# FFN norms and the end norm of an encoder step: the inverse root on 128x136 values in four quadrants

### What does this kernel compute?

```python
def rmsnorm(x, g):
    xf = x.astype(F32)
    y = xf * lax.rsqrt(jnp.mean(xf * xf, axis=-1, keepdims=True) + EPS)
    return (y * g.astype(F32)).astype(x.dtype)

def half_ffn(x, g, w_gu, w_down):
    gate, up = jnp.split(rmsnorm(x, g) @ w_gu, 2, axis=-1)   # hidden width 2816
    return x + FFN_RESIDUAL * ((jax.nn.silu(gate) * up) @ w_down)
...
for l in range(DEPTH):
    x = half_ffn(x, ffn1_norm[l], ...)
    x = token_mix(x, ..., mix_norm[l], ...)
    x = half_ffn(x, ffn2_norm[l], ...)
y = rmsnorm(x, final_norm)
```

### What does the change do?

The sum over partitions is made in four quarters of 136 tokens: quarter q goes to partitions 32q to 32q+31 of one bank, so that one 128x136 tile holds all 544 sums. Root and reciprocal work on that tile. Four more matmuls (spread), with one column of the identity matrix, broadcast, as the stationary operand, bring each quarter back to all 128 partitions, and ScalarE copies the 128x544 result from PSUM to rstd. In a feed-forward block the reciprocal moves up in VectorE's list, ahead of the low part of S1 of pair 2; the spread stands in TensorE's list behind p5 of pair 2, and VectorE waits for ScalarE's copy where it took the reciprocal. In the first block the root moves to the front of open_cycles. TensorE's pairs 1 and 2 stand outside its loop in every opening phase, and not only in the first. At the end the spread is made twice, into two pairs of banks: VectorE multiplies from one, ScalarE copies the other into rstd for GpSimd. The norm of the token mix is as it was.

```diff
@@ -69,6 +69,7 @@
 OUT_HI_ORDER = (0, 1, 2, 4, 5, 6, 3, 7)
 OUT_LO_ORDER = (0, 1, 2, 4, 3, 5, 6, 7)
 FIRST_PIECE = 3
+QUARTER = T // 4
 
 
 def phase_job(p, j):
@@ -544,6 +545,16 @@
             q = j % PAIRS
             return banks[:, 2 * q:2 * q + 2, 0:width]
 
+        root_q = rstd[:, 0:QUARTER]
+
+        def quarter_bank(q):
+
+            return banks[SAMPLE * q:SAMPLE * (q + 1), 2 * SUM_PAIR, 0:QUARTER]
+
+        def spread_place(pair_of, q):
+
+            return banks[:, 2 * pair_of + q // 2, (q % 2) * QUARTER:(q % 2 + 1) * QUARTER]
+
         def halves(ap):
             return ap.rearrange("p (a b) -> p a b", a=2)
 
@@ -580,11 +591,11 @@
         x_loaded = [sem(f"x_loaded{k}") for k in range(KD)]
         const_loaded, eps_set = sem("const_loaded"), sem("eps_set")
         gain_loaded = sem("gain_loaded")
-        rstd_copied = sem("rstd_copied")
         xg_hi_set, xg_set = sem("xg_hi_set"), sem("xg_set")
         sq_one, sq_sum = sem("sq_one"), sem("sq_sum")
         norm_summed = sem("norm_summed")
         rms_set, rstd_set = sem("rms_set"), sem("rstd_set")
+        inverse_set, spread_done = sem("inverse_set"), sem("spread_done")
         sums_made, s3_made = sem("sums_made"), sem("s3_made")
         s1_copied, p5_copied, u2_copied = sem("s1_copied"), sem("p5_copied"), sem("u2_copied")
         c11_read, c12_read, c21_read, c22_read = sem("c11_read"), sem("c12_read"), sem("c21_read"), sem("c22_read")
@@ -635,7 +646,7 @@
         TABLES = 7 * 16
 
         PL = {zq_hi_set: 1, zq_set: KQ, uq_hi_set: BH, uq_set: BH, output_done: KD // 2, lo_split: UNITS, hi_split: UNITS, chunk_used: UNITS, result_read: JOBS, xg_hi_set: 3 * KD,
-              xg_set: 3 * KD, sq_one: 3 * (KD - 1), sq_sum: 3 * KD, norm_summed: NORMS, rms_set: NORMS, rstd_set: NORMS,
+              xg_set: 3 * KD, sq_one: 3 * (KD - 1), sq_sum: 3 * KD, norm_summed: NORMS, rms_set: NORMS, rstd_set: NORMS, inverse_set: NORMS - 1, spread_done: NORMS - 1,
               gate_silu: PAIR_COUNT, h_hi_set: PAIR_COUNT, down_scaled: 2 * PHASES * KD, h_set: PAIR_COUNT,
               sums_made: 3 * (PAIR_COUNT - 2), s3_made: PAIR_COUNT - 2, parked_read: 2, parked_scaled: 2, parked_silu: 2,
               parked_made: 2, parked_hi_set: 2, parked_set: 2, s1_copied: PAIR_COUNT, p5_copied: PAIR_COUNT, u2_copied: PAIR_COUNT, c11_read: PAIR_COUNT,
@@ -720,8 +731,15 @@
             def root(l, k):
 
                 act.wait_ge(norm_summed, nth(norm_summed, l, k + 1))
-                nc.scalar.activation(halves(rstd[:, :]), pair(3 if k == N_WIN else SUM_PAIR), ACT.Sqrt, bias=epsb[:, 0:1],
-                                     scale=1.0 / D).then_inc(rms_set, 1)
+                if k == N_WIN:
+                    nc.scalar.activation(halves(rstd[:, :]), pair(3), ACT.Sqrt, bias=epsb[:, 0:1], scale=1.0 / D).then_inc(rms_set, 1)
+                else:
+                    nc.scalar.activation(root_q, banks[:, 2 * SUM_PAIR, 0:QUARTER], ACT.Sqrt, bias=epsb[:, 0:1], scale=1.0 / D).then_inc(rms_set, 1)
+
+            def copy_rstd(l, p):
+
+                act.wait_ge(spread_done, nth(spread_done, l, p // PHASES + 1))
+                nc.scalar.activation(halves(rstd[:, :]), pair(SUM_PAIR), ACT.Copy).then_inc(rstd_set, 1)
 
             def gained_hi(m, column):
                 nc.scalar.activation(xg_hi[:, m, :], x[:, m, :], ACT.Copy, scale=column).then_inc(xg_hi_set, 1)
@@ -799,13 +817,14 @@
 
             def open_cycles(l, p):
 
+                if opens_all(l, p):
+                    root(l, N_UP1)
                 make_hi(l, ("up", p, 2, "S2"))
                 copy_s1(l, p, 2, 0)
                 make_hi(l, ("up", p, 2, "S4"))
                 make_hi(l, ("up", p, 2, "S3"))
-                if opens_all(l, p):
-                    root(l, N_UP1)
                 copy_p5(l, p, 2, 0)
+                copy_rstd(l, p)
                 make_hi(l, ("up", p, 3, "A11"))
                 make_hi(l, ("up", p, 2, "A22"))
                 silu(l, p, 1, 0)
@@ -1147,9 +1166,9 @@
 
 
             act.wait_ge(norm_summed, DEPTH * NORMS + 1)
-            nc.scalar.activation(halves(rstd[:, :]), pair(0), ACT.Sqrt, bias=epsb[:, 0:1], scale=1.0 / D).then_inc(rms_set, 1)
-            act.wait_ge(rstd_set, DEPTH * NORMS + 1)
-            nc.scalar.activation(pair(1), halves(rstd[:, :]), ACT.Copy).then_inc(rstd_copied, 1)
+            nc.scalar.activation(root_q, banks[:, 2 * SUM_PAIR, 0:QUARTER], ACT.Sqrt, bias=epsb[:, 0:1], scale=1.0 / D).then_inc(rms_set, 1)
+            act.wait_ge(spread_done, DEPTH * PL[spread_done] + 2)
+            nc.scalar.activation(halves(rstd[:, :]), pair(3), ACT.Copy).then_inc(rstd_set, 1)
             for m in range(0, KD, 2):
                 act.wait_ge(y_set[m], 1)
                 act.dma_start(y_out[:, m, :], x[:, m, :]).then_inc(y_stored, 16)
@@ -1262,6 +1281,11 @@
                 nc.vector.scalar_tensor_tensor(xg_lo[:, m, :], x[:, m, :], column, xg_hi[:, m, :].bitcast(f32),
                                                ALU.mult, ALU.subtract).then_inc(xg_set, 1)
 
+            def reciprocal_quarters(l, p):
+                which = p // PHASES
+                dve.wait_ge(rms_set, nth(rms_set, l, (N_UP2 if which else N_UP1) + 1))
+                nc.vector.reciprocal(root_q, root_q).then_inc(inverse_set, 1)
+
             def reciprocal_root(l, k):
                 dve.wait_ge(rms_set, nth(rms_set, l, k + 1))
                 nc.vector.reciprocal(rstd[:, :], rstd[:, :]).then_inc(rstd_set, 1)
@@ -1419,6 +1443,7 @@
                 read_c11(l, p, 1, 0)
                 make_lo(l, ("up", p, 1, "A22"))
                 make_lo(l, ("up", p, 2, "A12"))
+                reciprocal_quarters(l, p)
                 make_lo(l, ("up", p, 2, "S1"))
                 third_sum(l, p, 2)
                 up_cycle(l, p, 1, first_norm=N_UP2 if p else N_UP1)
@@ -1484,7 +1509,8 @@
                 if n + 1 < PAIR_N:
                     make_lo(l, ("up", p, n + 1, "S4"), i)
                 if first_norm is not None:
-                    reciprocal_root(l, first_norm)
+                    alone(dve)
+                    dve.wait_ge(rstd_set, nth(rstd_set, l, first_norm + 1))
                     scale_c11(l, p, n, i)
                     scale_c12(l, p, n, i)
                 if n + 1 == PAIR_N and opens(p):
@@ -1719,15 +1745,12 @@
                 ffn(l, 1)
 
             dve.wait_ge(rms_set, DEPTH * NORMS + 1)
-            nc.vector.reciprocal(rstd[:, :], rstd[:, :]).then_inc(rstd_set, 1)
-            dve.wait_ge(rstd_set, DEPTH * NORMS + 1)
+            nc.vector.reciprocal(root_q, root_q).then_inc(inverse_set, 1)
+            dve.wait_ge(spread_done, DEPTH * PL[spread_done] + 1)
             for m in range(KD):
                 if m not in LATE_Y:
                     dve.wait_ge(y_gained, ORDER.index(m) + 1)
-                    factor = halves(rstd[:, :]) if m == 0 else pair(1)
-                    if m == 1:
-                        dve.wait_ge(rstd_copied, 1)
-                    nc.vector.tensor_tensor(halves(x[:, m, :]), halves(x[:, m, :]), factor, ALU.mult).then_inc(y_set[m], 1)
+                    nc.vector.tensor_tensor(halves(x[:, m, :]), halves(x[:, m, :]), pair(1), ALU.mult).then_inc(y_set[m], 1)
 
 
         @block.tensor
@@ -1857,7 +1880,16 @@
             def sum_of_squares(l, norm):
 
                 pe.wait_ge(sq_sum, nth(sq_sum, l, norm * KD))
-                sum_of(sqacc, SUM_PAIR).then_inc(norm_summed, 1)
+                for q in range(4):
+                    done = mm(quarter_bank(q), ones[:, 0:SAMPLE], sqacc[:, q * QUARTER:(q + 1) * QUARTER], start=True, stop=True)
+                done.then_inc(norm_summed, 1)
+
+            def spread(count, pair_of):
+
+                pe.wait_ge(inverse_set, count)
+                for q in range(4):
+                    done = mm(spread_place(pair_of, q), ident[:, SAMPLE * q:SAMPLE * q + 1].to_broadcast([P, P]), root_q, start=True, stop=True)
+                done.then_inc(spread_done, 1)
 
             def add_squares(l, tiles):
 
@@ -1865,11 +1897,10 @@
                 for j in tiles:
                     pe.wait_ge(sq_one, j + 1)
                     acc = SQUARES[j % len(SQUARES)]
-                    for half, done in ((0, None), (1, norm_summed if j == KD - 1 else sq_sum)):
-                        added = mm(banks[:, 2 * SUM_PAIR + half, 0:HALF], ones, acc[:, half * HALF:(half + 1) * HALF],
+                    for q in range(4):
+                        added = mm(quarter_bank(q), ones[:, 0:SAMPLE], acc[:, q * QUARTER:(q + 1) * QUARTER],
                                    start=j == 0, stop=j == KD - 1, skip_group_check=True)
-                        if done is not None:
-                            added.then_inc(done, 1)
+                    added.then_inc(norm_summed if j == KD - 1 else sq_sum, 1)
 
             def up_open(l, p):
 
@@ -1891,8 +1922,8 @@
                 p6(l, p, 1, ready=(t2_set, lambda k: t_count(which, k)))
                 if opens_all(l, p):
```

(24 more changed lines are left out.)

### Where does the old version spend its time?

The page is one execution under the profiler, slowest core; times in us unless marked ns, Lnnn a source line. Parts: engine busy times, 40 slices in busy tenths (PEclk is TensorE's granted clock), DMA queues, the critical chain, the costliest instruction groups (busy, mean ns, idle before and its releaser), DMA issues. The chain is left out here.

```text
span 2086.7 us, 42589 instructions
## 1 busy us (share of the span) xinstructions
PE 2027.3 (97%) x15834; PEld 1935.9 (93%) x15834; DVE 1474.1 (71%) x2559; ACT 975.6 (47%) x2046; POOL 567.4 (27%) x473
## 2 busy tenths in 40 slices
PE   7999999999999899999999999999999999999997
PEld 7999999997679899999989999999966789999997
DVE  7984996454756995697789659855456589848963
ACT  6551554324654653354455325533246455515542
POOL 2320440212333440232134024213033333203411
PEclk9999999999999999999999999999999999999998
DMA  3233224432001224223322422335310012332231
GB/s 140 101 132 110 92 97 155 149 136 94 1 22 37 83 100 165 72 101 128 115 81 101 152 72 101 136 117 202 109 37 6 27 41 101 131 122 92 101 142 64
DMA packets 58869, 206.88 MB, mean 99 GB/s; under 512 B 6808, under 2 KB 8728, under 8 KB 58200
## 3 DMA queue, kind: packets, MB, share of 16 engines
q1 hardware_dynamic: 51840, 186.80, 24.7%
q10 hardware_dynamic: 6884, 18.10, 2.3%
HBM read 198.06 MB, written 7.41 MB: 98 GB/s over the span
## 5 line engine op out<-in xcount | busy, mean ns | idle before, releaser
L1259 DVE SCALAR_TENSOR_TENSOR w_lo<-raw,w_hi 128x512 fp32r<-128x512 f32 (+2 forms) x306 | 338.8, 1111 | 181.7 <-ACT w_hi L718 181.0
L718 ACT ACTIVATE w_hi<-raw 128x512 fp32r<-128x512 f32 (+2 forms) x306 | 222.9, 733 | 291.1 <-PE banks L1744 258.4
L1768 PE MATMUL banks<-xg_hi,w_hi 128*128 128x272 f32 x1008 | 292.1, 290 | 15.0 <-DVE w_lo L1259 10.7
L1185 POOL TENSOR_TENSOR w_sum<-raw 128x512 f32<-128x512 f32 x84 | 119.4, 1421 | 668.2 <-PE banks L1768 359.7
L1768 PE MATMUL banks<-xg_hi,w_lo 128*128 128x272 f32 x1008 | 292.6, 290 | 0.0
L1768 PE MATMUL banks<-xg_lo,w_hi 128*128 128x272 f32 x1008 | 290.9, 289 | 0.0
L1768 PEld LDWEIGHTS banks<-xg_hi,w_hi 128*128 128x128 f32 x1008 | 190.4, 189 | 17.7 <-DVE w_lo L1259 15.2
L1768 PE MATMUL banks<-t_hi,v_hi 128*128 128x272 f32 x672 | 194.8, 290 | 6.2 <-DVE up L1443 3.6
L1768 PE MATMUL banks<-t_hi,w_hi 128*128 128x272 f32 x672 | 194.8, 290 | 1.5 <-DVE t_lo L1288 1.5
L1768 PE MATMUL banks<-t_hi,w_lo 128*128 128x272 f32 x672 | 195.2, 290 | 0.0
L1768 PE MATMUL banks<-t_lo,w_hi 128*128 128x272 f32 x672 | 194.3, 289 | 0.0
(11 more groups left out here) (233 smaller groups left out, 5337.2 us busy)
## 6 DMA issues: line engine op xcount, KB each, us to landing
raw<-w_stream SPq DMA_DIRECT2D x352, 512.0 KB, 3.6
mla_quv<-w_mla ACTq DMA_DIRECT2D x2, 2048.0 KB, 13.0
bias<-bias_in ACTq DMA_DIRECT2D x2, 1698.5 KB, 7.9
x<-x_in ACTq DMA_DIRECT2D x4, 272.0 KB, 7.1
x<-x_in SPq DMA_DIRECT2D x4, 272.0 KB, 7.7
av_out<-vt ACTq DMA_DIRECT2D x2, 544.0 KB, 2.8
ak_out<-ak ACTq DMA_DIRECT2D x2, 544.0 KB, 4.2
ckv_out<-ckv ACTq DMA_DIRECT2D x2, 544.0 KB, 3.4
```

Of the source, the lines that this page charges most:

```text
L718: nc.scalar.activation(hi, from_, ACT.Copy).then_inc(hi_split, 1)
L1185: done = nc.gpsimd.tensor_tensor(total, a21, a22, ALU.add)
L1259: nc.vector.scalar_tensor_tensor(lo, from_, 1.0, hi.bitcast(f32), ALU.mult, ALU.subtract).then_inc(lo_split, 1)
L1768: done = mm(banks[:, bank, 0:HALF], w[:, wk], v[k], start=fresh and k == 0 and step == 0, stop=k == KD // 2 - 1 and step == 2, skip_group_ ...
```

### How fast was the old version?

| | |
|---|---|
| time, median of 3 runs (lowest to highest) | 2091.43 us (2089.35 to 2092.0) |
| the profiled execution's own time | 2088.55 us |
| its span in the trace | 2086.7 us |
| mean granted TensorE clock | 0.996 |
| TensorE matmul busy | 2027.3 us, 97% |
| VectorE busy | 1474.1 us, 71% |
| ScalarE busy | 975.6 us, 47% |
| GpSimd busy | 567.4 us, 27% |

### What was predicted before the run?

TensorE, 97% busy, was taken to bound the kernel. Gains of 0.2 us over the four norms and 0.7 at the end made 0.9 us less, 2090.5 us, range 2087.3 to 2093.5.

### What happened to the run time?

The edit hardly moved the run time (-0.39%).

| | before | after |
|---|---|---|
| median of 5 runs | 2089.76 us (2089.35 to 2092.0) | 2081.59 us (2080.15 to 2084.09) |
| ratio, 95% interval | | 0.9961 (0.995 to 0.9971) |
| profiled execution, its span | 2088.55, 2086.7 us | 2084.09, 2082.3 us |
| mean granted clock of that execution | 0.996 | 0.992 |
| TensorE matmul, VectorE busy | 2027.3, 1474.1 us | 2029.8, 1463.7 us |

The changed kernel is 8.2 us faster; from the interval, 6 to 10 us. The profiled execution of the changed kernel is the longest of its five, with the lowest clock, and that of the kernel before is 1.2 us under its median, so the two traces differ by 4.4 us only.

A forecast was written before the change was run, and what follows sets the result against it.

The forecast's parts named there:

- TensorE is pushed back 1.0 us and gets 1.4 back: At feed-forward norms: delay and spread cost TensorE about 1.0 us, the vanished L1450 wait returns 1.4; 0.2 gained over four norms.
- The first norm: First feed-forward norm, one of three with the L1450 wait: 0.4 us gained.
- The third norm: Third feed-forward norm, counted like the other norms with the L1450 wait: 0.4 us gained.
- The fourth norm: Fourth feed-forward norm, counted as the one without the L1450 wait: 1.0 us lost.
- The sum in four quadrants costs what it cost before: TensorE's sum over partitions: 544 columns take 1.18 us as four passes; at the end it stays 1.2 us.
- The spread, 1.1 us: TensorE's four 136-column spread matmuls, in eight passes, move the same columns as the sum: about 1.1 us.
- The reciprocal's 0.9 us: VectorE's reciprocal on a quarter of the columns: 3.54 us falls to 0.9, so VectorE gains 2.6 us per norm.
- The end, 0.7 us gained, with GpSimd setting it: After the last tile: VectorE multiplies about 2 us earlier, GpSimd starts as before and ends near 2081.7; 0.7 us gained.
- The way to slower that I named: Full weight loads per spread pass, fetch stalls at three openings: 1.5 us a norm or more, about 2096 us; slower 0.08.

### Why was the prediction wrong?

I forecast 0.9 us of gain, 2090.5 us, in a range down to 2087.3. The change gave 8.2 us (ratio 0.9961, interval 0.995 to 0.9971), and in a second measurement 7.9.

**The main cause.** Around a feed-forward norm VectorE's list, and not TensorE's, set how long that piece of the kernel took, and the change shortened that list. In the kernel before, from the first sum of pair 1 to the third sum of pair 2 at the second norm, VectorE needs 18.10 us and waits for nothing. The change takes 2.55 us of reciprocal (3.54 to 0.99) out of it and puts in a wait of 1.08 us for the spread; the piece takes 16.54. Its list was as full at norms 3 and 4; at the first VectorE had 2.4 us of waits in 19.93 us (1.44 for TensorE, 0.96 for ScalarE's root). What each norm gave, by the starts of the same instructions in a run and in the kernel before:

| us gained | norm 1 | norm 2 | norm 3 | norm 4 | together |
|---|---|---|---|---|---|
| changed kernel | 2.2 | 1.6 | 0.4 | 0.9 | 5.1 |
| the same, second measurement | 2.8 | 1.3 | 0.4 | 1.2 | 5.7 |
| feed-forward norms changed, end as before | 3.5 | 1.6 | 0.3 | 1.1 | 6.5 |
| kernel before, reciprocal cut to 136 columns (the rest left out) | 3.1 | 1.3 | -0.2 | 1.4 | 5.6 |
| changed kernel, 2.68 us of idle reciprocals put back at each norm | 2.2 | 0.3 | 0.5 | 0.2 | 3.3 |
| kernel before, TensorE's pairs outside the loop | 0.0 | 0.4 | 0.1 | 0.0 | 0.4 |
| kernel before, end norm changed | 0.0 | 0.4 | 0.0 | -0.4 | 0.0 |

The last two rows leave VectorE's work at the norms as it was, so 0.4 us at a norm is chance; at norm 1 chance is larger, as the first three rows have the same code there and gave 2.2 to 3.5. With the reciprocal alone cut, and nothing changed on TensorE, the kernel was 5.2 us faster (0.9975, 0.9965 to 0.9986). With VectorE's time put back, most of the gain at norms 2 and 4 is gone, and the kernel took 3.9 us more than the changed one. So at these two norms VectorE's list is shown as the cause by two opposite changes. At norm 1 it is not the only one: a shorter list alone gives 3.1 us there, and the changed kernel keeps its 2.2 us with the list made long again. TensorE's own sums of squares got cheaper there, the root comes earlier, and in that trace GpSimd's sums slowed two of VectorE's operations instead of three (1.4 us). The shares at norm 1 are not separated. The end adds 0.8 us in the traces. In the second measurement the norms and the end gave 6.4 us (5.7 and 0.7), which is the whole difference of the spans (2086.7 and 2080.3 us). The medians there differ by 7.6, as the kernel before was profiled in an execution 1.0 us under its median.

**"TensorE is pushed back 1.0 us and gets 1.4 back": the step that failed.** I set what TensorE loses at a norm against one printed wait, that for the product that frees a bank (L1450), and took the rest as staying. In the change's trace three waits in a row are gone. These are TensorE's waits at the second norm of the kernel before:

```profile
707.04 0.39 PE L1768 MATMUL banks<-xg_hi,w_hi 128*128 128x272 f32 x1 [1.30 <-DVE banks L1450]
...
709.43 0.39 PE L1768 MATMUL banks<-t_hi,v_hi 128*128 128x272 f32 x1 [0.63 <-ACT u L768]
...
713.10 0.39 PE L1768 MATMUL banks<-t_hi,v_hi 128*128 128x272 f32 x1 [0.40 <-DVE up L1443]
```

They print 2.33 us. Comparing the starts of the same matmuls in the two traces, TensorE leads by 0.80 us before the first of them (699.45 and 698.65) and by 3.82 after the last (713.10 and 709.28): 3.0 us came back, not 1.4. A printed wait is less than what it costs: TensorE's last matmul before it counts as busy for 0.29 us where matmuls otherwise start every 0.13, and the first one after it is followed by its next only after 0.23. What TensorE was pushed back before that point was 1.4 us (a lead of 2.2 fell to 0.8), where I had said 1.0. Net 1.6 instead of 0.4.

**The first norm.** I forecast 0.4 us; it gave 2.2 and 2.8, the largest miss of the four. I left out that in this block TensorE sums the squares tile by tile: 3.5 us each time at two places in the kernel before, 1.1 and 1.6 us in the changed one. Waits for low parts of weights (1.07 and 0.92 us) took back a part of that.

**The third norm.** I forecast 0.4 us and it gave 0.4, but by luck. VectorE's piece got 1.56 us shorter (18.10 to 16.54), and 1.3 us were lost just ahead of it to a piece at half clock, behind a wait of 2.6 us of TensorE (granted clock 0.89 between 1050 and 1065 us, 1.00 in the kernel before).

**The fourth norm.** I forecast a loss of 1.0 us there, because TensorE had no wait for L1450 at it. It gained 0.9 and 1.2. Which norm lacks that wait is chance: with only the end norm changed, it was the second whose piece took 16.65 us, and the fourth took 18.10. VectorE's list was full there too, and the piece gained when that list got shorter, without that wait printed in it.

**The sum in four quadrants costs what it cost before.** Wrong: eight passes into four groups of 32 partitions take 0.44 us, the four full ones 1.08. At the second norm it gave nothing: TensorE then waited longer for the next low part of weights (4.27 us instead of 3.71), VectorE's work again. At the first, where TensorE sums eight tiles and not one, it did count (above). By the Trainium skill, TensorEngine Tiling (Array Packing), section Tiling Modes, column tiles of 32 work in parallel on loads and matmuls. The trace agrees, with 0.44 against 1.08 us.

**The spread, 1.1 us.** About right in size at the feed-forward norms: 0.84 us at full clock. At the end it took twice that, 3.99 us for the two. The reciprocal's 0.9 us was right (0.99).

**The end, 0.7 us gained, with GpSimd setting it.** Right in size and in the engine, in part by luck: 0.8 us (15.98 to 15.21 us from the last scaling; 15.25 in the second trace), and the chain that ends last is GpSimd's second product. With the end norm changed alone, no gain could be measured (1.3 us faster to 2.5 slower). VectorE multiplied 1.4 us earlier and not 2, and GpSimd started 1.1 us later and not at the same time. The trace puts the clock beside it: between 2070 and 2075.5 us the granted clock was 0.54, near 1.2 GHz, after TensorE had done little but wait since its last product, and both spreads together took 3.99 us. GpSimd then needed 2.63 instead of 3.17 us for its two tiles. So the last product ended only 0.2 us sooner (11.57 us behind the last scaling, where VectorE's ended at 11.77), and the other 0.6 us lie behind it: 3.6 instead of 4.2 us to the end of the span, which I had not forecast.

**The way to slower that I named,** full weight loads and stalls on longer code, 1.5 us a norm: no run shows it. The spread at the feed-forward norms was no dearer than its estimate, and TensorE's pairs outside the loop alone changed nothing (0.9997, 0.9988 to 1.0007).

**What stays open.** The parts don't add up: the feed-forward norms alone gave 4.6 us (interval 2.5 to 6.7), the end alone nothing (2.5 slower to 1.3 faster), both together 8.2 (6.1 to 10.5). In the trace with the norms alone the norms gave 6.5 us, and 3.0 were lost again to half clock in the token mix (granted clock 0.81 between 1588 and 1606 us); the changed kernel lost 1.5 there in one trace and nothing in the other. The piece ahead of norm 3 is in all four traces in which VectorE's list was shorter and in none of the other four, although TensorE waited as long there (2.6 us) in the kernel with VectorE's time put back. Whether the change brings such pieces about, by the moment at which TensorE waits, or chance does, was not settled: each kernel but the changed one has one trace.

### What carries over to other kernels?

- Where an engine feeds the busiest one and its own list has no gap over a stretch, take the length of that stretch from its list: what is taken out of it, less the waits put in, is the estimate of the gain (1.5 us a norm here, 1.6 and 1.3 measured at the second norm). Then look at what lies just ahead of the stretch, as the gain can be lost there (norm 3: 1.6 us in the stretch, 0.4 in the kernel). Single printed waits of the busiest engine show where the lag surfaces, not how large it is; compare the starts of the same instruction in two traces.
- A value that stands the same in all partitions can be worked on in quarters and spread again by matmuls, for 0.84 us of TensorE here, if the engine that is relieved has the full list. At the end, at half clock, each spread took 2.0 us and the gain was small.
- An operation moved to another engine and back adds a wait of its own (1.08 us here); work placed in that wait is free until it is full.

### What did the runs show of the hardware?

- VectorE's reciprocal in float32, on 128 partitions: 3.54 us for 544 columns, 0.99 for 136, so about 6.3 ns a column and 0.1 us beside. ScalarE's root: 0.71 and 0.37 us.
- VectorE's subtraction of two SBUF operands, 128x512, takes 0.68 us alone and 1.78 beside GpSimd's sums; the reciprocal, with one operand, is not slowed by them. The Trainium skill, SBUF — State Buffer, section SBUF: two separate sides, says that a VectorE operation with two SBUF inputs and a GpSimd operation that reads SBUF exclude each other for a whole instruction. The trace agrees, with 1.1 us more for that operation and none for the reciprocal. So a long one-operand operation hides GpSimd's work, and shortening it gave 0.9 of 2.55 us back.
- TensorE, 128x136 float32 passes: eight in 0.44 us into four 32-column groups, eight in 1.09 us with full stationary operands, sixteen in 3.99 us at a granted clock of 0.54 and in 3.52 at 0.66.
- The same code at the same place had a piece of half clock in one execution and none in another (0.91 and 1.00 between 1588 and 1606 us), and that was worth 1.5 us. Another piece, behind a wait of TensorE of 2.1 to 2.6 us, stands in four of the eight traces (0.89 between 1050 and 1065 us, 1.00 in the others) and cost 1.3 us in the changed kernel.
